# Order of the first loads, layout of the weights and order of the first values in an eight-core decoder trunk

### Which function is being tuned?

```python
# x: (8, 2048, 1024), 4 layers, w_in: (4, 1024, 9216)
def rmsnorm(x, g):
    xf = x.astype(jnp.float32)
    y = xf * lax.rsqrt(jnp.mean(xf * xf, axis=-1, keepdims=True) + EPS)
    return (y * g.astype(jnp.float32)).astype(x.dtype)

for layer in range(4):
    h = rmsnorm(x, g_norm[layer])
    proj = h @ w_in[layer]
    a_u, a_v, a_gate, q, k, v, b_gate, gate_logits = jnp.split(proj, splits, axis=-1)
    y_a = chunked_spatial_gating(gelu(a_u), gelu(a_v), ...) * silu(a_gate)
    y_b = dilated_attention(q, k, v) * silu(b_gate)       # 16 heads of 64
    g_a, g_b = jnp.split(sigmoid(gate_logits), 2, axis=-1)
    x = x + (g_a * (y_a @ w_proj_a[layer]) + g_b * (y_b @ w_proj_b[layer])) @ w_out[layer]
return rmsnorm(x, g_final)
```

### What does the change do?

GpSimd's first weight load now waits for the first half of x block 0, and SyncE asks for block 0 only; blocks 1, 2 and 3 are asked for by ScalarE, between its other work, without a wait for weights. The tables DIST and MULT are asked for when the last half of x has landed. The host lays every weight chunk out as 128 rows of 8 x 256 contiguous values. TensorE makes four rows at a time of half 0 in blocks 0 and 1 channel tile by channel tile (`first_rows`), as the tiles of `norm` come, and the statistics of blocks 1, 2 and 3 come after 8, 12 and 15 rows where they came after 0, 8 and 13. The orders of ScalarE and VectorE follow.

```diff
 def tensor_program
-    def v_rows(l, n0, n1):
+    def v_rows(l, n0, n1, banks=None):
...
             bank = 4 + n % 4
+            if banks:
+                bank = banks[n - n0]
...
+    def first_rows(n0, s, c0, banks):
+
+        if n0 == 0:
+            v_weights[0:2] = [acquire(), acquire()]
+        for r in range(4):
+            begin(("v", 0, c0, 4 * s + r), banks[r])
+        for ct in range(8):
+            eng.wait_ge(sem["ht"], s * 8 + ct + 1)
+            for r in range(4):
+                i = 4 * s + r
+                for j in range(2):
+                    ins = mm(ps[banks[r]][:, j * 256:(j + 1) * 256], m.HT[:, ct, i * 128:(i + 1) * 128],
+                             v_weights[2 * c0 + j][:, ct, :], ct == 0 and j == 0, ct == 7)
+                if ct == 7:
+                    end(("v", 0, c0, i), ins)
+
     eng.wait_ge(sem["ones"], 1)
     stats(0, 0, 2)
+    first_rows(0, 0, 0, (4, 5, 6, 7))
+    v_rows(0, 4, 8, (0, 1, 4, 5))
     stats(0, 1, 3)
-    v_rows(0, 0, 8)
+    first_rows(8, 1, 0, (6, 7, 0, 1))
     stats(0, 2, 2)
-    v_rows(0, 8, 13)
+    v_rows(0, 12, 15)
     stats(0, 3, 3)
-    v_rows(0, 13, 32)
+    v_rows(0, 15, 32)
 def scalar_program
+    def load_x(s):
+        for c0 in (0, 4):
+            eng.dma_start(out=m.XT[:, c0:c0 + 4, s * 512:(s + 1) * 512],
+                          in_=d["x"][c0 * 128:(c0 + 4) * 128, s * 512:(s + 1) * 512].rearrange("(c p) t -> p c t", p=128)
+                          ).then_inc(sem["xs"][2 * s + c0 // 4], 16)
+
     block_squares(0, 0)
     rstd(0, 0)
+    load_x(1)
+    v_rows(0, 0, 2)
+    load_x(2)
+    v_rows(0, 2, 6)
     block_squares(0, 1)
+    load_x(3)
+    v_rows(0, 6, 8)
     rstd(0, 1)
-    v_rows(0, 0, 4)
     block_squares(0, 2)
-    v_rows(0, 4, 8)
+    v_rows(0, 8, 12)
     rstd(0, 2)
-    v_rows(0, 8, 10)
     block_squares(0, 3)
-    v_rows(0, 10, 14)
+    v_rows(0, 12, 14)
     rstd(0, 3)
     v_rows(0, 14, 32)
 def vector_program
     variance(0, 0)
     norm(0, 0)
+    v_rows(0, 0, 8)
     variance(0, 1)
-    norm(0, 1, 0, 4)
-    v_rows(0, 0, 2)
-    norm(0, 1, 4, 8)
-    v_rows(0, 2, 8)
+    norm(0, 1)
+    v_rows(0, 8, 12)
     variance(0, 2)
-    v_rows(0, 8, 10)
     norm(0, 2, 0, 4)
-    v_rows(0, 10, 12)
+    v_rows(0, 12, 14)
     norm(0, 2, 4, 8)
-    v_rows(0, 12, 14)
     variance(0, 3)
 def gpsimd_program
+    eng.wait_ge(sem["xs"][0], 16)
     for i, w in enumerate(chunks):
...
-        eng.dma_start(out=m.W[i % NSLOT], in_=w.rearrange("(kt p) f -> p kt f", p=128)).then_inc(sem["w"][i % NSLOT], 16)
+        eng.dma_start(out=m.W[i % NSLOT], in_=w.rearrange("p (kt f) -> p kt f", kt=8)).then_inc(sem["w"][i % NSLOT], 16)
         if i == NSLOT - 1:
+            eng.wait_ge(sem["xs"][7], 16)
             eng.dma_start(out=m.DIST, in_=d["dist"]).then_inc(sem["tables"], 16)
 def sync_program
-    for s in range(4):
-
-        if s == 1:
-            eng.wait_ge(sem["w"][0], 16)
-            eng.wait_ge(sem["w"][1], 16)
-        if s == 2:
-            eng.wait_ge(sem["w"][2], 16)
-            eng.wait_ge(sem["w"][3], 16)
-        for c0 in (0, 4):
-            eng.dma_start(out=m.XT[:, c0:c0 + 4, s * 512:(s + 1) * 512],
-                          in_=blocks(d["x"], c0, c0 + 4, s)).then_inc(sem["xs"][2 * s + c0 // 4], 16)
+    for c0 in (0, 4):
+        eng.dma_start(out=m.XT[:, c0:c0 + 4, 0:512], in_=blocks(d["x"], c0, c0 + 4, 0)).then_inc(sem["xs"][c0 // 4], 16)
 def build
-    dram("w_in", [NL, D, 9216], F32, "ExternalInput")
-    for name in ("w_pa", "w_pb", "w_o"):
-        dram(name, [NL, D, D], F32, "ExternalInput")
+    dram("w", [len(weight_order()), 128, 8 * WCOLS], F32, "ExternalInput")
 def kernel
+    for i, (name, l, c) in enumerate(weight_order()):
+        w[i] = source[name][l, :, c:c + WCOLS].reshape(8, 128, WCOLS).transpose(1, 0, 2)
```

More of the change, by code:

```diff
@@ L177, in far_queries, with weight_order @@
     return block.rearrange("p (e x m) -> p x e m", e=2, x=8)[:, x, :, :]
-def weight_chunks(d):
+def weight_order():
     chunks = []
     for l in range(NL):
-        w_in = lambda base, j: d["w_in"][l, :, base + j * WCOLS: base + (j + 1) * WCOLS]
-        sq = lambda name, j: d[name][l, :, j * WCOLS:(j + 1) * WCOLS]
+        w_in = lambda base, j: ("w_in", l, base + j * WCOLS)
+        sq = lambda name, j: (name, l, j * WCOLS)
         chunks += [w_in(5120, j) for j in range(4)]
@@ L195, in weight_chunks @@
             chunks += [sq("w_pa", j), w_in(7168, j)]
-        chunks += [sq("w_o", j) for j in range(4)] * 2
+        chunks += [sq("w_o", j) for j in range(4)]
+    return chunks
+def weight_chunks(d):
+    place = {key: i for i, key in enumerate(weight_order())}
+    chunks = []
+    for l in range(NL):
+        mine = [key for key in weight_order() if key[1] == l]
+        for key in mine + mine[-4:]:
+            chunks.append(d["w"][place[key]])
     return chunks
@@ L591, in tensor_program, with scalar_program @@
             stats(NL, 3, 7)
-def scalar_program(eng, m, ps, ps2, sem, v):
+def scalar_program(eng, m, ps, ps2, sem, v, d):
     def act(out, in_, func, scale=1.0):
@@ L1290, in build @@
         block.tensor(lambda eng: tensor_program(eng, m, ps, sem, v, len(chunks)))
-        block.scalar(lambda eng: scalar_program(eng, m, ps, ps2, sem, v))
+        block.scalar(lambda eng: scalar_program(eng, m, ps, ps2, sem, v, d))
         block.vector(lambda eng: vector_program(eng, m, ps, sem, v))
@@ L1326 @@
     dist, mult = tables()
+    source = {"w_in": f32(w_in), "w_pa": f32(w_proj_a), "w_pb": f32(w_proj_b), "w_o": f32(w_out)}
+    w = np.empty((len(weight_order()), 128, 8, WCOLS), dtype=np.float32)
+    for i, (name, l, c) in enumerate(weight_order()):
+        w[i] = source[name][l, :, c:c + WCOLS].reshape(8, 128, WCOLS).transpose(1, 0, 2)
+    w = w.reshape(len(weight_order()), 128, 8 * WCOLS)
     shared = {
-        "w_in": f32(w_in), "w_pa": f32(w_proj_a), "w_pb": f32(w_proj_b), "w_o": f32(w_out),
+        "w": w,
         "w_s": f32(f32(w_s).transpose(0, 3, 1, 2)).reshape(NL, 128, 1024), "bs": np.ascontiguousarray(np.broadcast_to(f32(b_s).reshape(NL, 1, 1024), (NL, 128, 1024))),
```

### Where does the old version spend its time?

The page is one execution under the profiler, slowest core; times in us unless marked ns, Lnnn a source line. Parts: engine busy times, 40 slices in busy tenths (PEclk is TensorE's granted clock), DMA queues, the critical chain, the costliest instruction groups (busy, mean ns, idle before and its releaser), DMA issues.

```text
span 3234.3 us, 67262 instructions; the slowest of 8 cores (3229.1 to 3234.3 us)
## 1 busy us (share of the span) xinstructions
PE 3143.7 (97%) x24608; PEld 1789.9 (55%) x24608; DVE 1723.8 (53%) x2781; ACT 1469.4 (45%) x2317; POOL 183.7 (6%) x214
## 2 busy tenths in 40 slices
PE   6999999999999999999999999999999999999998
PEld 4666447444766644744475654564447665465443
DVE  4588314653568722564357872256344886236635
ACT  3488416322268832631227882353132887244213
POOL 0000000000000000000000000000010000000000
PEclk9999999999999999999999999999999999999999
DMA  7635233324553432223454532333245444333235
GB/s 182 123 85 96 51 40 40 40 29 57 107 105 86 92 59 40 38 30 40 59 117 100 101 70 48 40 40 40 36 63 136 82 98 81 40 40 40 27 40 143
DMA packets 414540, 224.92 MB, mean 70 GB/s; under 512 B 174736, under 2 KB 404496, under 8 KB 414224
## 3 DMA queue, kind: packets, MB, share of 16 engines
q0 software_dynamic: 216608, 109.36, 26.8%
q1 hardware_dynamic: 197616, 111.26, 12.4%
HBM read 296.37 MB, written 33.55 MB: 102 GB/s over the span
## 4 chain that ended last, share of the span: by engine, by line
PE 83%; ACT 5%; DVE 5%; issue 5%; DMA 1%; DVEq 0%; ACTq 0%; POOL 0%; SPq 0%; POOLq 0%
PE ps L236 83%; ACT arena L596 5%; DVE arena L836 3%; DVE arena L862 1%; DMA arena<-w_in 1%; DMA arena<-x 0%; DVE arena L915 0%; DVEq L840 0%; POOL arena L1166 0%; DVEq L948 0%; DVE arena L912 0%; ACTq L693 0%; ACTq L690 0%; ACTq L600 0%; DVEq L1282 0%
## 5 line engine op out<-in xcount | busy, mean ns | idle before, releaser
L236 PE MATMUL ps<-arena 128*128 128x512 bf16 (+5 forms) x24608 | 3143.7, 293 | 78.3 <-ACT arena L596 38.8
L236 PEld LDWEIGHTS ps<-arena 128*128 128x128 bf16 (+1 forms) x24608 | 1789.9, 101 | 1431.9 <-issue 170.4
L596 ACT ACTIVATE arena<-ps 128x512 bf16<-128x512 f32 (+4 forms) x1600 | 1094.9, 707 | 1477.1 <-PE ps L236 1385.8
L836 DVE TENSOR_TENSOR arena<-ps,arena 128x512 bf16<-128x512 f32 (+2 forms) x768 | 518.9, 689 | 796.0 <-PE ps L236 743.0
L836 DVE TENSOR_TENSOR arena<-arena 128x1024 bf16<-128x1024 bf16 (+4 forms) x1000 | 584.3, 592 | 326.9 <-ACT arena L596 299.6
L596 ACT ACTIVATE arena<-arena 128x512 bf16<-128x512 f32 (+2 forms) x432 | 258.9, 628 | 170.9 <-DVE arena L836 126.4
L1166 POOL DMA_DIRECT2D arena<-w_in x144 | 126.4, 880 | 1955.3 <-PE ps L236 1954.4
L836 DVE TENSOR_TENSOR ps<-ps,arena 128x512 f32<-128x512 f32 x128 | 79.8, 692 | 129.6 <-PE ps L236 129.6
L862 DVE SCALAR_TENSOR_TENSOR arena<-arena 128x512 bf16<-128x512 f32 (+1 forms) x160 | 108.0, 747 | 5.3 <-ACT arena L596 5.3
L912 DVE CAST arena<-ps 128x512 bf16<-128x512 f32 x128 | 88.3, 690 | 32.6 <-PE ps L236 29.9
L880 DVE CAST arena<-ps 128x512 bf16<-128x512 f32 x64 | 43.9, 687 | 113.5 <-PE ps L236 113.5
(11 more groups left out here) (11 smaller groups left out, 34.1 us busy)
## 6 DMA issues: line engine op xcount, KB each, us to landing
arena<-w_in POOLq DMA_DIRECT2D x144, 512.0 KB, 7.4
arena<-vd SPq DMA_DIRECT2D x256, 192.0 KB, 4.1
vd<-arena SPq DMA_DIRECT2D x128, 192.0 KB, 2.1
arena<-w_o POOLq DMA_DIRECT2D x32, 512.0 KB, 5.9
arena<-vd SPq DMA_DIRECT2D x32, 384.0 KB, 6.7
arena<-x SPq DMA_DIRECT2D x8, 1024.0 KB, 12.8
arena<-w_pb POOLq DMA_DIRECT2D x16, 512.0 KB, 5.9
arena<-w_pa POOLq DMA_DIRECT2D x16, 512.0 KB, 5.9
```

The lines of the kernel that those rows point to most:

```text
L236: return eng.matmul(out, lhsT=lhsT, rhs=rhs, start=start, stop=stop, skip_group_check=True)
L596: return eng.activation(out=out, in_=in_, func=func, scale=scale)
L836: return eng.tensor_tensor(out=out, in0=a, in1=b, op=op)
```

### How fast was the old version?

| what | before |
|---|---|
| median of 3 runs | 3236.47 us (3235.24 to 3237.83) |
| profiled execution, span of its slowest core | 3234.3 us (cores: 3229.1 to 3234.3) |
| TensorE matmul busy | 3143.7 us, 97% of the span |
| VectorE, ScalarE busy | 1723.8 us (53%), 1469.4 us (45%) |
| DMA, share of 16 engines: GpSimd's queue, the hardware queues | 26.8%, 12.4% |
| packets and bytes of GpSimd's queue | 216608, 109.36 MB |

### Did it help?

About level: a run takes 0.32% less time than it did.

| what | before | after |
|---|---|---|
| median of 8 runs each | 3238.55 us | 3226.86 us |
| ratio, 95% interval | 1 | 0.9968 (0.9956 to 0.998) |
| profiled execution: its own time, span of its slowest core | span 3234.3 us | 3226.49 us, span 3225.0 us |
| packets and bytes of GpSimd's queue | 216608, 109.36 MB | 30240, 109.36 MB |

Some executions of every kernel here are lengthened by a lower granted clock on one die or both; the two medians above include them, the ratios and the times of the experiments leave them out. The change is worth 0.32%, about 10.4 us of 3236.5.

A forecast was written before the change was run, and what follows sets the result against it. TensorE, busy 97% of the span, was taken as the bound. Values from about 16 us, ending near 88, without the 2.9 us wait, gave 15 us; less 2 for slower loads, 13: 3223 us, 8 in 10 between 3216 and 3231.

The forecast's parts named there:

- TensorE bounds the kernel, and an earlier start is carried to the end nearly one for one: Whole kernel: matmuls busy for 97% of the span; an earlier start of TensorE's dense work lasts to the end almost whole.
- The values, which began behind the statistics of x block 1, begin with block 0: Layer 0's values: dense stretch began at 37.11 us behind block 1's statistics; now eight rows need only block 0.
- They begin at about 16 us, if the first weights are there by then: Start of layer 0: block 0's second half at 10 us, multiplications at 15, TensorE at about 16, weights asked at some 7.
- Eight rows and the statistics, then about 4 us idle until the first tile of block 1: Layer 0's values: eight rows take 15.5 us, to 31.5; block 1's statistics end near 34, its first tile comes near 37.
- 24 rows and two statistics take about 51 us and end near 88: Rest of layer 0's value stage: 24 rows take 46.6 us, two statistics about 4 us, ending near 88 us.
- The 2.9 us wait for the query weights goes: Before layer 0's queries, which started at 102.95 us: faster weight loads take away TensorE's 2.9 us wait.
- The way to slower: blocks 1 to 3 land late and leave TensorE idle three times: Layer 0's x loads: 16 us each, some 7 us extra idle each, 21 us lost, about 3243 us; slower given 0.04.
- The 2 us taken off for slower loads: Start of layer 0: an allowance of 2 us for slower loads, cutting the forecast gain from 15 us to 13.

### Why was the prediction right, with its start too early?

The forecast was 3223 us, 13 us sooner than before; measured were 3226.86 us against 3238.55 us, a ratio of 0.9968 (0.9956 to 0.998), about 10.4 us. Point by point:

- *TensorE bounds the kernel, and an earlier start is carried to the end nearly one for one.* Right. The first query copy came 10.9 us sooner (95.2 us for 106.1) and the fixed load in the last layer 10.3 us sooner.
- *The values, which began behind the statistics of x block 1, begin with block 0.* Right: the first value came at 22.39 us, where the dense stretch had begun at 37.11.
- *They begin at about 16 us, if the first weights are there by then.* This is the step that was mis-sized, by 6.4 us. The first half of x landed at 9.3 us and not at 7 (in the kernel before it had landed at 9.5, so nothing there showed 7), the second at 12.7 and not at 10, and the multiplications began at 17.91 us and not at 15: with weights at hand the first value would have begun near 18.8 (0.9 us after the multiplications, as in the run with the weights asked for at once), which is 2.8 us of it. The other 3.6 are the weights, which were not there: they were asked for only at 9.94 us, behind that first half of x, and were in at 22.15 us, 12.2 us later, where the estimate left 9. TensorE stood 6.9 us in all. All that followed was about 6 us late.
- *Eight rows and the statistics, then about 4 us idle until the first tile of block 1.* Right: dense work from 22.39 to 39.80 us, then 3.4 us idle.
- *24 rows and two statistics take about 51 us and end near 88.* The length came out, but by luck: from the first tile of block 1 (43.21 us, forecast 37) to the copy of the last value row (93.47 us) it is about 50 us. The forecast took 1.94 us a row from a stretch of 404 matmuls that held twenty of the statistics already, and then counted statistics again. At the end of the stage rows are copied out 1.74 us apart, so that 24 rows and 4 us of statistics would take some 46 us. Two terms that the forecast put at nothing filled the gap: about 6 us at half the clock behind the 3.4 us idle, worth some 3 us (an estimate: half of the 6), and 1.4 us of waits for tiles of the later blocks (0.34 and 1.06 us).
- *The 2.9 us wait for the query weights goes.* Right. It was worth more than its length: behind that wait the clock had been granted at 0.52 to 0.63 for some 4 us, so that the 64 query matmuls began slowly. From the copy of the last value row to that of the first query 5.9 us passed before and 1.7 after, 4.2 us less.
- *The way to slower: blocks 1 to 3 land late and leave TensorE idle three times.* The landing was as slow as feared, 9.6 to 17.6 us from asking with a median of 14.4, but the idle time did not come: ScalarE stood 1.19 us for one of them, and TensorE, which had rows of other blocks to make, 1.4 us beyond the 3.4 us that were counted.

So the value stage ended 6.7 us sooner (last row copied at 93.47 us for 100.20) where the forecast had 12, and the queries gave 4.2 where it had 2.9. The 2 us taken off for slower loads covered part of the late start, and so the time fell well inside the range.

The main cause of the gain is the start of the values before x block 1 is in, worth 6.7 of the 10.9 us at the first query copy; the other 4.2 us are the wait for the query weights and the slow matmuls behind it. The early start needs several parts at once. With the layout alone the kernel was 4.9 us faster (0.9985), mostly by losing the wait for the query weights. With everything but the layout it gained nothing (1.0003): TensorE stood 15.4 us for weights on the slowest core. With everything but the wait that holds the weights back behind x, it gained nothing either (1.0003): x block 0 was complete at 25.1 us in place of 12.7 and the values began at 31.4 us. With layout and x first but the old order, it ran near 3232.5 us, not told from the layout alone: TensorE had a finished block 0 at 24.6 us and began its dense work at 38.75. With the first rows made whole, and not tile by tile, the time was about 7.5 us over that of the changed kernel, in two runs without an interval. The forecast named the parts, but gave nearly all of the gain to the order and to the layout only the wait of 2.9 us; the runs show that the order gains nothing without the layout.

Two things stay open. The new order of TensorE, the requests for blocks 1 to 3 without a wait for weights, and the later place of the tables were always in or out together; that the order is needed is argued from block 1, which was complete only at 34.8 us in the changed kernel, and what the other two are worth was not measured. And that x loses when weights are read in long packets is shown by the landing times; how the DMA engines shared their turns packet by packet was not measured. The Trainium skill, "DMA: Bandwidth & Descriptors", section "Queues, rings and completion order", says that an engine takes turns between its queues packet by packet. By that rule a queue with longer packets would take more of the time, and the landing of x with the layout alone (26.3 us for 14.5) agrees.

### What carries over to other kernels?

At the start of a kernel, rank the loads by who needs them first, and hold the others back with a wait: bytes that share the DMA engines delay each other, and which ones lose can change with the packet length. Work that can begin on a part should stand ahead, in an in-order engine's program, of work that needs the next part. Before crediting one part of such a change, run it without each of its parts: here the gain was gone without the layout, and gone again without the one wait in front of the weights.

### What did the runs show of the hardware?

Weights in long contiguous rows move in a seventh of the packets (30240 for 216608, for the same 109.36 MB) and take less of the DMA engines (20.0% of their span for 26.8%), so a packet is slower but a byte is cheaper by a quarter. The price was not expected: asked for together with x, the long packets moved the landing of x's second half from 14.5 to 26.3 us, and on every core from under 15 to over 25.

The clock fell after waits that look short. In the changed kernel, windows of TensorE (us, length, busy time and instructions, granted clock, DMA share, GB/s):

```profile
20.00:22.40 2.40, 0.01 (x1) 0.50 0.95 141
22.40:24.00 1.60, 1.60 (x8) 0.50 0.97 197
24.00:26.00 2.00, 2.00 (x15) 0.70 0.97 176
26.00:28.00 2.00, 2.00 (x21) 1.00 1.00 215
...
39.00:43.00 4.00, 0.76 (x3) 0.91 1.00 292
43.00:45.00 2.00, 1.79 (x9) 0.50 1.08 302
45.00:47.00 2.00, 2.00 (x11) 0.50 0.95 294
47.00:49.00 2.00, 2.00 (x11) 0.50 1.04 305
49.00:52.00 3.00, 3.00 (x29) 0.99 0.94 253
```

After 6.9 us idle the values begin at half the clock, and again after 3.4 us idle, the second time for 6 us. In the kernel before, the wait of 2.9 us for the query weights did the same:

```profile
100.00:103.00 3.00, 0.10 (x2) 1.00 0.91 271
103.00:105.00 2.00, 2.00 (x7) 0.63 0.61 48
105.00:107.00 2.00, 2.00 (x6) 0.52 1.01 90
107.00:109.00 2.00, 2.00 (x11) 1.00 1.06 119
```

Seven and six matmuls of 512 columns in 2 us, then eleven. The two levels are 1.2 and 2.4 GHz. The Trainium skill, "TensorE: Matmul & The Clock Gate", Part 1, names just these two for this gate and says that an idle engine starts again at the lower one; the windows here agree. Not every wait did this: one core of the kernel before stood 1.61 us for the same weights and made its queries at the full pace.

The granted clock alone can mislead. Another core of the changed kernel stood 4.9 us for the first weights and began its values at 20.35 us; its windows read

```profile
16.00:22.00 6.00, 1.65 (x8) 1.00 1.02 140
22.00:26.00 4.00, 4.00 (x29) 1.00 0.98 191
26.00:30.00 4.00, 4.00 (x39) 1.00 1.00 284
```

The clock reads 1.00 throughout, but the first eight matmuls take 1.65 us, as the eight at 0.50 above do in 1.60, and only later is the pace full. The kernel before made its first value matmuls, from 39 to 42 us, at the same low pace beside a reading of 1.00. Whether the reading or something else is at fault there is not shown; the pace of matmuls of one shape is the safer sign.
